# Both channel pairs of a recurrence in step, with buffers of their own

### What is the reference?

```python
xn = rms_norm(x, g_pre_mix)
q, k, v, u, g_rnn, g_a, g_b = split(xn @ w_in)
o = stick_breaking_attention(q, k_all, v_all)
uc = causal_conv(u, conv_past, w_conv, b_conv)         # width 4, per channel
r = sigmoid(uc @ w_r + b_r); i = sigmoid(uc @ w_i + b_i)   # 8 blocks of 64
log_a = -8 * softplus(-lam) * r
a = exp(log_a)
h[t] = a[t] * h[t-1] + sqrt(1 - exp(2 * log_a[t])) * i[t] * uc[t]
y_b = (h * gelu(g_rnn)) @ w_b_out
mix = (sigmoid(g_a) * (o @ w_a_out) + sigmoid(g_b) * y_b) @ w_o
x = x + rms_norm(mix, g_post_mix)
x = x + rms_norm(relu(rms_norm(x, g_pre_ffn) @ w_up)**2 @ w_down, g_post_ffn)
```

### What does the change do?

A generator now runs one channel pair, and `drive` steps three generators: the projections and the two pairs. The tiles `uc`, `ucb`, `rr`, `ii`, `aa` and `tq` hold four channel groups instead of two, and their resources are split by pair (those of `hcar` by channel group, of `hs` by pair). The product with the gate stands behind `drive`. To make room, `gts` is split: gain 0 is loaded at the start, the other three ahead of the last stage; `identf` shares a tile with `tmpc`.

```diff
-        gts = sb("gts", [128, 4, D])
+        gpre = sb("gpre", [128, D])
+        gsel = {}
+
+        def g_ap(idx):
+            return gpre[:, :] if idx == 0 else gsel["gts3"][:, idx - 1, :]
...
         for i in range(4):
-            S.dma(sp, gts[:, i, :], gv[i, :, :], [], [C])
+            if i == 0:
+                S.dma(sp, gpre[:], gv[0, :, :], [], [C])
...
-        uc = sb("uc", [128, 2, 512], F32, es1)
+        uc = sb("uc", [128, 4, 512], F32, es1)
...
         def rnn_pair(cp2, n, chunk0, conv_src, conv_out, scan_fn, ub_r):
-            Ruc, Rucb, Rrr, Rii, Raa, Rtq = R["uc"], R["ucb"], R["rr"], R["ii"], R["aa"], R["tq"]
+            Ruc, Rucb, Rrr, Rii, Raa, Rtq = (R[nm, cp2] for nm in ("uc", "ucb", "rr", "ii", "aa", "tq"))
+            c0_, c1_ = 2 * cp2, 2 * cp2 + 2
...
             yield
-            cp(act, ucb[:, :, 0:n], uc[:, :, 0:n], [Ruc], [Rucb])
+            cp(act, ucb[:, c0_:c1_, 0:n], uc[:, c0_:c1_, 0:n], [Ruc], [Rucb])
...
-        def rnn(c):
+        def rnn(c, cp2):
...
-            for cp2 in range(2):
-                yield from rnn_pair(cp2, 512, c == 0, lambda ct, j: ub[:, ct, j:j + 512], lambda k2: uc[:, k2, :], scan_p, ub_r)
-            tt(dve, HG_all[:, :, c * 128:(c + 1) * 128], hs[:, :, :], gyA[c % 2][:], ALU.mult, [R["hs"], R["gelu", c % 2]], [R["HG", c]])
-
-        def drive(g1, g2):
-            gens = [g for g in (g1, g2) if g is not None]
+            yield from rnn_pair(cp2, 512, c == 0, lambda ct, j: ub[:, ct, j:j + 512], lambda ct: uc[:, ct, :], scan_p, ub_r)
+
+        def drive(*gs):
+            gens = [g for g in gs if g is not None]
             while gens:
                 for g in list(gens):
...
         for c in range(16):
...
-            drive(front(c + 1) if c + 1 < 16 else None, rnn(c))
+            drive(front(c + 1) if c + 1 < 16 else None, rnn(c, 0), rnn(c, 1))
+            tt(dve, HG_all[:, :, c * 128:(c + 1) * 128], hs[:, :, :], gyA[c % 2][:], ALU.mult,
+               [R["hs", 0], R["hs", 1], R["gelu", c % 2]], [R["HG", c]])
...
         xnH = sb("xnH", [128, 8, NTH], BF16, es5)
+        gsel["gts3"] = sb("gts3", [128, 3, D], F32, es5)
+        for i_ in range(3):
+            S.dma(sp, gsel["gts3"][:, i_, :], gv[i_ + 1, :, :], [], [C])
```

More of the change, by code:

```diff
@@ L232, in _body @@
             r_.excl = True
-        identf = sb("identf", [128, 128])
         ident = sb("ident", [128, 128], BF16)
@@ L239, in _body @@
         tmpc = sb("tmpc", [128, 128])
+        identf = tmpc
         mneg = sb("mneg", [128, 128], BF16)
@@ L332, in norm_stats @@
             if out_bf is not None:
-                stt(out_bf, src, st[:, 2:3], gts[:, g_idx, :], ALU.mult, ALU.mult, [src_res, st_r, C], [out_res])
+                stt(out_bf, src, st[:, 2:3], g_ap(g_idx), ALU.mult, ALU.mult, [src_res, st_r, C], [out_res])
             return st, st_r
@@ L489, in _body @@
         ubA = [sb(f"ub{i}", [128, 4, 515], F32, es1) for i in range(3)]
-        uc = sb("uc", [128, 2, 512], F32, es1)
[L491 to L495, removed]
+        uc = sb("uc", [128, 4, 512], F32, es1)
+        ucb = sb("ucb", [128, 4, 512], BF16, es1)
+        rr = sb("rr", [128, 4, 512], F32, es1)
+        ii = sb("ii", [128, 4, 512], F32, es1)
+        aa = sb("aa", [128, 4, 512], F32, es1)
+        tq = sb("tq", [128, 4, 512], F32, es1)
         hs = sb("hs", [128, 4, 128], F32, es1)
@@ L505, in _body @@
             S.op(pool, lambda i_=i_: nc.gpsimd.memset(ubA[i_][:], 0.0), [], [R["ub", i_]])
-        S.op(pool, lambda: nc.gpsimd.memset(hcar[:], 0.0), [], [R["hcar"]])
+        S.op(pool, lambda: nc.gpsimd.memset(hcar[:], 0.0), [], [R["hcar", ct_] for ct_ in range(4)])
         def proj_fm(col0, ncols_tiles, rhs3, rhs_res, n, evac):
@@ L536, in rnn_pair @@
         def rnn_pair(cp2, n, chunk0, conv_src, conv_out, scan_fn, ub_r):
-            Ruc, Rucb, Rrr, Rii, Raa, Rtq = R["uc"], R["ucb"], R["rr"], R["ii"], R["aa"], R["tq"]
+            Ruc, Rucb, Rrr, Rii, Raa, Rtq = (R[nm, cp2] for nm in ("uc", "ucb", "rr", "ii", "aa", "tq"))
+            c0_, c1_ = 2 * cp2, 2 * cp2 + 2
             for k2 in range(2):
                 ct = 2 * cp2 + k2
-                o = conv_out(k2)
+                o = conv_out(ct)
                 ts(dve, o, conv_src(ct, 0), cvec[:, ct, 0:1], cvec[:, ct, 4:5], ALU.mult, ALU.add, [ub_r, C], [Ruc])
@@ L548, in rnn_pair @@
                 bk, bk_r = banks.next()
-                mm(bk[:, 0:n], wr[:, ct, :], ucb[:, k2, 0:n], True, True, [Rucb, C], [bk_r])
-                act_fn(rr[:, k2, 0:n], bk[:, 0:n], AF.Sigmoid, [bk_r, C], [Rrr], bias=cvec[:, ct, 5:6])
+                mm(bk[:, 0:n], wr[:, ct, :], ucb[:, ct, 0:n], True, True, [Rucb, C], [bk_r])
+                act_fn(rr[:, ct, 0:n], bk[:, 0:n], AF.Sigmoid, [bk_r, C], [Rrr], bias=cvec[:, ct, 5:6])
                 bk, bk_r = banks.next()
-                mm(bk[:, 0:n], wi[:, ct, :], ucb[:, k2, 0:n], True, True, [Rucb, C], [bk_r])
-                act_fn(ii[:, k2, 0:n], bk[:, 0:n], AF.Sigmoid, [bk_r, C], [Rii], bias=cvec[:, ct, 6:7])
+                mm(bk[:, 0:n], wi[:, ct, :], ucb[:, ct, 0:n], True, True, [Rucb, C], [bk_r])
+                act_fn(ii[:, ct, 0:n], bk[:, 0:n], AF.Sigmoid, [bk_r, C], [Rii], bias=cvec[:, ct, 6:7])
             yield
@@ L556, in rnn_pair @@
                 ct = 2 * cp2 + k2
[L557 to L560, removed]
+                act_fn(aa[:, ct, 0:n], rr[:, ct, 0:n], AF.Exp, [Rrr, C], [Raa], scale=coef[:, ct:ct + 1])
+                act_fn(tq[:, ct, 0:n], rr[:, ct, 0:n], AF.Exp, [Rrr, C], [Rtq], scale=coef2[:, ct:ct + 1])
+            act_fn(tq[:, c0_:c1_, 0:n], tq[:, c0_:c1_, 0:n], AF.Ln, [Rtq, C], [Rtq], bias=c_one[:, 0:1], scale=-1.0)
+            act_fn(tq[:, c0_:c1_, 0:n], tq[:, c0_:c1_, 0:n], AF.Exp, [Rtq], [Rtq], scale=0.5)
             yield
-            tt(dve, ii[:, :, 0:n], ii[:, :, 0:n], uc[:, :, 0:n], ALU.mult, [Rii, Ruc], [Rii])
-            tt(dve, tq[:, :, 0:n], tq[:, :, 0:n], ii[:, :, 0:n], ALU.mult, [Rtq, Rii], [Rtq])
+            tt(dve, ii[:, c0_:c1_, 0:n], ii[:, c0_:c1_, 0:n], uc[:, c0_:c1_, 0:n], ALU.mult, [Rii, Ruc], [Rii])
+            tt(dve, tq[:, c0_:c1_, 0:n], tq[:, c0_:c1_, 0:n], ii[:, c0_:c1_, 0:n], ALU.mult, [Rtq, Rii], [Rtq])
             if chunk0:
                 for t in range(3):
-                    ts(dve, tq[:, :, t * 128:(t + 1) * 128], tq[:, :, t * 128:(t + 1) * 128], validt[:, t:t + 1], None, ALU.mult, None,
-                       [Rtq, C], [Rtq])
+                    ts(dve, tq[:, c0_:c1_, t * 128:(t + 1) * 128], tq[:, c0_:c1_, t * 128:(t + 1) * 128], validt[:, t:t + 1], None,
+                       ALU.mult, None, [Rtq, C], [Rtq])
             yield
@@ L620, in scan_s @@
                 for s in range(2):
-                    S.op(dve, lambda ct=ct, s=s, k2=k2: nc.vector.tensor_tensor_scan(
-                        out=hs[:, ct, s * 64:(s + 1) * 64], data0=aa[:, k2, s * 64:(s + 1) * 64], data1=tq[:, k2, s * 64:(s + 1) * 64],
-                        initial=hin[:, ct, s:s + 1], op0=ALU.mult, op1=ALU.add), [R["aa"], R["tq"], R["hin"]], [R["hs"]])
+                    S.op(dve, lambda ct=ct, s=s: nc.vector.tensor_tensor_scan(
+                        out=hs[:, ct, s * 64:(s + 1) * 64], data0=aa[:, ct, s * 64:(s + 1) * 64], data1=tq[:, ct, s * 64:(s + 1) * 64],
+                        initial=hin[:, ct, s:s + 1], op0=ALU.mult, op1=ALU.add), [R["aa", cp2], R["tq", cp2], R["hin"]], [R["hs", cp2]])
         for cp2 in range(2):
             for _ in rnn_pair(cp2, 128, False, lambda ct, j: ubs[:, ct, :, j:j + 64],
-                              lambda k2: uc[:, k2, 0:128].rearrange("p (s t) -> p s t", s=2), scan_s, R["ubs"]):
+                              lambda ct: uc[:, ct, 0:128].rearrange("p (s t) -> p s t", s=2), scan_s, R["ubs"]):
                 pass
-        tt(dve, HG_all[:, :, OWN_S * 128:(OWN_S + 1) * 128], hs[:, :, :], gyA[0][:], ALU.mult, [R["hs"], R["gelu", 0]], [R["HG", OWN_S]])
-        cp(dve, hout[:], hs[:, :, :].rearrange("p c (s t) -> p c s t", s=2)[:, :, :, 63], [R["hs"]], [R["hout"]])
+        tt(dve, HG_all[:, :, OWN_S * 128:(OWN_S + 1) * 128], hs[:, :, :], gyA[0][:], ALU.mult, [R["hs", 0], R["hs", 1], R["gelu", 0]], [R["HG", OWN_S]])
+        cp(dve, hout[:], hs[:, :, :].rearrange("p c (s t) -> p c s t", s=2)[:, :, :, 63], [R["hs", 0], R["hs", 1]], [R["hout"]])
         S.dma(pool, hT_s[:, :, :], hout[:], [R["hout"]], [], final=True)
@@ L685, in scan_p @@
                     ct = 2 * cp2 + k2
[L686 to L690, removed]
-            for cp2 in range(2):
-                yield from rnn_pair(cp2, 512, c == 0, lambda ct, j: ub[:, ct, j:j + 512], lambda k2: uc[:, k2, :], scan_p, ub_r)
-            tt(dve, HG_all[:, :, c * 128:(c + 1) * 128], hs[:, :, :], gyA[c % 2][:], ALU.mult, [R["hs"], R["gelu", c % 2]], [R["HG", c]])
-        def drive(g1, g2):
-            gens = [g for g in (g1, g2) if g is not None]
+                    S.op(dve, lambda ct=ct: nc.vector.tensor_tensor_scan(
```

(17 more changed lines are left out.)

### What did one profiled run look like?

How to read it: one execution, slowest core, us unless ns; L and a number is a source line. 1 busy time by engine, 2 the same in 40 slices (tenths; PEclk the granted TensorE clock), 3 DMA queues, 4 the chain that set the end, 5 groups by cost and what they waited for, 6 DMA issues and landing times.

```text
span 4876.0 us, 52871 instructions; the slowest of 8 cores (4843.2 to 4876.0 us)
## 1 busy us (share of the span) xinstructions
PE 3288.7 (67%) x15112; PEld 1219.5 (25%) x15112; DVE 2233.4 (46%) x2974; ACT 2474.2 (51%) x3336; POOL 371.0 (8%) x497
## 2 busy tenths in 40 slices
PE   1435445345358888898889888898666488274684
PEld 1222222122133222222222222222132233132232
DVE  1455555555523556445545555455444223434134
ACT  1244444444435889679977987798611111011111
POOL 1000000000010000000000000000010122110221
PEclk9667667676655889779987988788878799687797
DMA  3111111111021000100010001000262333461432
GB/s 80 52 52 48 48 51 51 50 48 48 31 36 35 1 1 1 35 1 1 1 35 1 1 1 35 1 1 1 57 99 53 73 52 52 109 90 52 87 58 76
DMA packets 152777, 195.61 MB, mean 40 GB/s; under 512 B 90464, under 2 KB 110960, under 8 KB 152304
## 3 DMA queue, kind: packets, MB, share of 16 engines
q0 software_dynamic: 91184, 85.76, 10.3%
q1 hardware_dynamic: 61312, 106.48, 7.3%
HBM read 204.24 MB, written 48.00 MB: 52 GB/s over the span
## 4 chain that ended last, share of the span: by engine, by line
PE 57%; ACT 18%; DVE 11%; issue 7%; DMA 6%; POOL 1%; ACTq 0%; DVEq 0%; SPq 0%; POOLq 0%
PE pb L284 55%; ACT sb_wtp L261 10%; DVE sb_junk L274 2%; DVE sb_xsb L274 2%; ACT L261 2%; PE pt L287 2%; ACT sb_tq L261 2%; DVE sb_uc L274 1%; DMA sb_xt<-X_d 1%; ACT sb_stat L261 1%; DMA sb_xt<-xf 1%; DMA sb_W<-w_in 1%; DVE sb_rr L686 1%; DVE sb_gy L264 1%; POOL sb_hT L264 1%
## 5 line engine op out<-in xcount | busy, mean ns | idle before, releaser
L264 DVE TENSOR_TENSOR sb_S32p<-sb_S32p,sb_spp 128x1024 f32<-128x1024 f32 (+3 forms) x624 | 661.9, 1061 | 726.1 <-ACT sb_spp L261 722.3
L284 PE MATMUL pb<-sb_QT_all,sb_KTh 64*128 64x512 bf16 (+3 forms) x2560 | 763.8, 393 | 241.7 <-ACT sb_wtp L261 190.5
L287 PE MATMUL pt<-sb_ident,sb_xsb 128*128 128x128 bf16 x792 | 100.2, 306 | 983.4 <-DVE sb_xsb L274 983.4
L261 ACT ACTIVATE sb_wtp<-pb 128x1024 bf16<-128x1024 f32 (+3 forms) x640 | 573.5, 896 | 249.9 <-PE pb L284 226.4
L261 ACT ACTIVATE sb_spp<-sb_ep,sb_c_one 128x1024 bf16<-128x1024 f32 (+3 forms) x640 | 647.3, 1011 | 4.7
L261 ACT ACTIVATE sb_ep<-pb 128x1024 f32<-128x1024 f32 (+3 forms) x640 | 567.6, 887 | 85.3 <-PE pb L284 85.3
L284 PE MATMUL pb<-sb_spp,sb_ntri 128*128 128x512 bf16 (+3 forms) x1280 | 506.9, 396 | 0.0
L284 PE MATMUL pb<-sb_Sbp,sb_nones 128*128 128x512 bf16 (+3 forms) x1248 | 495.4, 397 | 0.0
L281 DVE CAST sb_Sbp<-sb_S32p 128x1024 bf16<-128x1024 f32 (+3 forms) x624 | 381.6, 612 | 110.7 <-PE pb L284 83.4
L284 PEld LDWEIGHTS pb<-sb_QT_all,sb_KTh 64*128 64x128 bf16 x2560 | 191.3, 95 | 923.2 <-issue 909.9
L284 PE MATMUL pb<-sb_wtp,sb_Vh 128*64 128x512 bf16 (+3 forms) x1280 | 393.4, 395 | 11.5 <-ACT sb_wtp L261 11.5
(11 more groups left out here) (198 smaller groups left out, 3868.4 us busy)
## 6 DMA issues: line engine op xcount, KB each, us to landing
sb_xt<-xf SPq DMA_DIRECT2D x96, 512.0 KB, 3.6
sb_xt<-X_d SPq DMA_DIRECT2D x17, 512.0 KB, 4.2
KT_d<-sb_ktc POOLq DMA_DIRECT2D x16, 512.0 KB, 3.6
V_d<-sb_vc POOLq DMA_DIRECT2D x16, 512.0 KB, 4.3
sb_KTh<-KT_d SPq DMA_DIRECT2D x16, 512.0 KB, 8.3
sb_Vh<-V_d SPq DMA_DIRECT2D x16, 512.0 KB, 6.6
sb_wu<-w_up POOLq DMA_DIRECT2D x8, 1024.0 KB, 8.9
sb_wd<-w_dn POOLq DMA_DIRECT2D x8, 1024.0 KB, 11.3
```

The lines of the kernel that those rows point to most:

```text
L261: S.op(act, lambda: nc.scalar.activation(out=out, in_=in_, func=func, **kw), reads, writes)
L264: S.op(q, lambda: q.eng.tensor_tensor(out=out, in0=in0, in1=in1, op=op), reads, writes)
L284: S.op(pe, lambda: nc.tensor.matmul(out, lhsT=lhsT, rhs=rhs, start=start, stop=stop, skip_group_check=skip), reads, writes)
L287: S.op(pe, lambda: nc.tensor.transpose(out=out, in_=in_, identity=ident[:]), reads + [R["const"]], writes)
```

### What were the times without the change?

| | us |
|---|---|
| time, median of 2 (4877.78 to 4879.71) | 4878.75 |
| the profiled execution: its time / span of its slowest core | 4877.16 / 4876.0 |
| stage one, chunks 5 to 9 (595 to 975 us): PE / DVE / ACT busy of 380 | 183.08 / 205.86 / 166.09 |
| from the first projection of a chunk to that of the next (744.88 to 820.08) | 75.20 |
| a pair's convolution on DVE (794.10 to 800.69) | 6.59 |
| a pair's cast on ACT | 1.03 |
| a pair's four sigmoids on ACT (806.94 to 809.38) | 2.44 |
| a pair's exponentials on ACT (811.17 to 816.01) | 4.84 |
| last recurrence, with no projections beside it (1310.38 to 1356.14) | 45.76 |
| loads of `gts`, 4, each from issue to landing | 3.4 |

### What was expected?

Program order, with TensorE waiting for four norm-and-transpose tiles a round, was taken as the bound. 15 rounds at 7.6 us (+114), last round -7, gain loads -10 and +10: about +107, predicted 4986 us, range 4945 to 5012.

### What happened to the run time?

New time over old: 1.0197, so slower.

The change makes the kernel slower: the ratio of the times is 1.0197, with a 95% interval of 1.0156 to 1.0237. On 4878.75 us that is +96 us (76 to 116); whether it is more or less than 2% the interval leaves open. The median of the eleven runs of the changed kernel is 5035.28 us, because in six of them the cores of one die or both ran at a lower clock, which the ratio leaves out; the other five took 4983 to 4991 us. The profiled execution took 4989.25 us, 112 more than that of before.

The account below looks back on a forecast made before the run.

Parts of the forecast that it names:

- Pair 1's convolution, cast, sigmoids and exponentials go on the path: Between a round's first tile and first projection: pair 1's work on VectorE and ScalarE adds 15.2 us to the path.
- The piece behind the last projection: From a round's last projection to the next tile's norm: 12.9 us before, about 6.2 after, so 6.7 less.
- Four matmuls leave the stream: In TensorE's projection stream of each round: four recurrence matmuls go, saving 0.9 us.
- Net 7.6 us a round: Each of 15 rounds: 15.2 us added less 7.6 removed leaves 7.6 us, +114 us in all.
- The split buffers were not what anything waited for: In the rounds of projections and recurrence: nothing waited for the buffers that are split; program order decides; no size given.
- The last round, with no projections: Sixteenth round: its two serial pairs, 45.8 us, overlap to about 38.5, a gain of 7 us.
- Moving three gain loads: Three loads of 3.4 us leave the serial start (-10 us) but precede the last stage's norms (+10 us).
- The strongest way to the other side: Tiles' statistics slip in with less delay, the shorter tail weighs as much: 4885 us; chance of within 2% 0.36.

### Why was the prediction right?

The cause of the slowdown is the order of emission, not the buffers. In these traces VectorE and ScalarE each work through their instructions in the order in which the kernel emits them, and the change moved the second channel pair of the recurrence from the steps of the projections to the steps of the four norm-and-transpose tiles. There TensorE has little to do but wait for VectorE and ScalarE; beside the projections, VectorE's and ScalarE's work is mostly hidden behind TensorE. With the wide tiles, split resources and moved gain loads kept, and the pairs run one after the other again, the round fell from 81.9 back to 74.5 us and the time to 1.0028 of before (0.9972 to 1.0085), against 1.0197 with the pairs in step. With both pairs in step but beside the projections it was 0.9964 of before (0.9930 to 0.9999), so being in step is not what costs. Nor is it TensorE's clock: the mean granted clock over the rounds (264 to 1350 us) is 0.68 before and 0.67 after, and the projections of a round took no longer (28.4 us against 29.9).

The Trainium skill, "PSUM — Partial Sum Buffer", section "Engine vs sequencer instructions", says that the queues of ScalarE, VectorE and GpSimd are strictly first in, first out. The trace of the changed kernel agrees: tile 2's statistics, with their data loaded, start on VectorE only at 778.88 us, behind pair 1's convolution, and tile 4's on ScalarE only at 803.25, behind pair 1's exponentials.

Point by point:

- *Pair 1's convolution, cast, sigmoids and exponentials go on the path, 15.2 us a round.* Measured 14.95 us, from the first norm to the first projection (47.38 against 32.43): the convolution 5.90 of it, cast and sigmoids 4.20, exponentials 4.85, where the sum had 6.5, 3.9 and 4.8.
- *The piece behind the last projection shortens by 6.7 us.* Measured 6.77 (6.11 against 12.88). *Four matmuls leave the stream, 0.9.* The stream was 1.5 us shorter in the rounds compared.
- *Net 7.6 us a round.* Measured 7.2 on average (81.9 against 74.7). The round on which the sum was built took 75.2 us, and others only 73.3; the changed kernel's rounds are all within 81.8 to 82.1 (core 2).
- *The split buffers were not what anything waited for.* Right: with the wide tiles kept and the pairs in turn the round is 74.5 us, as before. Buffers of their own do not help a pair past the tiles' norms, since both stand in one engine's order, on VectorE and on ScalarE.
- *The last round, with no projections, gains 7 us.* Measured 8.9 (45.8 to 36.9). One pair's convolution (6.3 us on VectorE) runs while ScalarE has the other's cast and sigmoids, and ScalarE loads a function's table once instead of three times (1.28 us each), since both pairs' sigmoids come before both pairs' exponentials. It is the one round in which there are no tiles to delay.
- *Moving three gain loads is worth nothing, 10 us off the start and 10 onto the last stage.* This term was mis-sized at both ends. The first matmul came 7.9 us earlier on average over the eight cores (86.7 to 78.8), and in the last stage the way from the store of the gated recurrence to the first use of the attention's output grew by 21.1 us (87.0 to 108.1). The 3.4 us that a gain load took at the start did not hold there: the first two took 3.93 and 9.13 us, and the first tile's load behind the three landed after 24.52 us instead of 12.72. With the gain loads moved alone, the traces show the same two shifts, and the time was 1.0006 of before (0.9971 to 1.0040), so the net of about 13 us is read from traces and not confirmed by times.

The terms as measured are 15 x 7.2 - 8.9 - 7.9 + 21.1 = +112 us. The two profiled executions differ by 112, the ratio gives +96 (76 to 116), and the forecast was +107. The full agreement with the 112 is in part luck, since the rest of the kernel, the attention above all, is not in the sum: from the end of the rounds to the store ahead of the last stage it took 2144.5 us after the change (core 7) and 2150.0 before (core 2).

What the sum did not say is which part of the 15.2 us makes the net loss. With pair 1's convolution alone ahead of the tiles and the rest of pair 1 still beside the projections, the round is 80.6 us, 6.1 above the 74.5 of the pairs in turn, and the time 1.0132 of before (1.0074 to 1.0190). The convolution was hidden beside the projections and shortened no tail, so nearly all of it is loss. Pair 1's cast, sigmoids and exponentials (8.7 us in the forecast) were partly in the open already, behind the last projection, so that moving them is nearly even: what is left of the 7.4 us between 81.9 and 74.5 is 1.3 us a round.

The strongest way to the other side, statistics slipping in ahead of the recurrence, did not happen. VectorE's waits for ScalarE ahead of tiles 3 and 4 are 8.49 and 5.79 us, as emission order demands. With both pairs beside the projections they are 0.8 us, and the round is 73.4 us on average, although the pairs are in step. That run also shows why this is no large gain: the casts now stop TensorE for 1.77 and 4.22 us in the middle of the projections, and scans and gate follow behind.

### What carries over to other kernels?

Splitting buffers and resources frees nothing when no wait in the trace is for them; look for the instruction whose wait a split would remove before making room for it. When generators are stepped by turns, each step's place in the emission order decides what it delays: put VectorE and ScalarE work into the stretch where TensorE is the engine that is busy, and keep it out of the stretch that feeds TensorE (with both pairs moved back beside the projections this kernel went from 1.0197 of its old time to 0.9964). Price a moved piece by where it was hidden before: here a 6.6 us convolution that was in the shadow cost 6.1 us a round when moved into the open, while ScalarE's work, partly open at its old place, cost 1.3 us.

### What did the runs show of the hardware?

- A function's table load on ScalarE takes 1.28 us and nothing more at a change of function in these streams. ScalarE's timeline of the run with both pairs beside the projections:

```profile
824.55 0.70 ACT L265 ACTIVATE sb_ii<-pb,sb_cvec 128x512 f32<-128x512 f32 x1
825.27 1.28 ACT L265 ACT_TABLE_LOAD   x1
826.57 0.72 ACT L265 ACTIVATE sb_aa<-sb_rr,sb_coef 128x512 f32<-128x512 f32 x1
```

  From the end of the last sigmoid (825.25) to the first exponential it is 1.32 us. The Trainium skill, "ScalarE: Activation LUTs", section "What ACT_TABLE_LOAD costs", adds about 1.38 us of draining to each switch; no such time stands in the trace, and the measurement decides.
- A load's time to landing is not fixed: a 512 KB tile of the input took 3.6 us (the median of 96 such loads before the change), 12.72 us as the first of the last stage, and 24.52 us there behind the three gain loads. The first two of eight weight loads at the start, now issued 8.5 to 10 us earlier, took 8.07 and 8.54 us instead of 6.39 and 6.13, which took back 4 of the 10 us. What they shared the queues with was not tried.
